# Token-major fp32 weight products on one Trainium2 core: 512 moving columns over two half-k units, in place of 256 columns over one unit

## The diff under test

The products `bv`, `br`, `out`, `xv` and `xw` go to a new form. A unit is now 512 rows by 512 columns of the weight; two units (the halves of k) fill two banks, one for each token tile, so a unit has 24 matmuls with 512 moving columns in place of 48 with 256. `bk` and all feature-major products stay. For `out` and `xw` the order is: first half of k for both column halves, then second half of k for both. ScalarE copies `bv` and `br` once both of their units are done, by token tile; the copy of `br` comes after those of `cum` and `end`. The last two heads' values of cross attention are copied by token tile, and the second tile by head (`xv_tile`, `xv_head`), after the rounding that stood ahead of them; the output product of head 2, `xo`, now waits for the copy of its head. The residual and its statistics go by 512 columns and token tile.

```diff
@@ plan_dense
-        p.unit((l, "bv", 0))
+        p.unit((l, "bv", 0), n=2)
...
-        p.unit((l, "bv", 1))
+        p.unit((l, "bv", 1), n=0)
... (br alike)
-        for n in range(4):
-            p.unit((l, "out", n))
+        for h in range(2):
+            for m in range(2):
+                p.unit((l, "out", m, h), n=0 if h else 2)
... (xw alike)
-        p.unit((l, "xv", 2))
+        p.unit((l, "xv", 1, 0), n=2)
         p.step((l, "xs", 3))
         p.step((l, "xp", 2))
         p.step((l, "xo", 1))
-        p.unit((l, "xv", 3))
+        p.unit((l, "xv", 1, 1), n=0)
@@ source
+        def half_rows(w, l, c0, half):
+            return w[l, 512 * half:512 * half + 512, c0:c0 + 512].rearrange("(k p) n -> p k n", p=P)
@@ scalar
-                def xattn_v(n):
-                    ready((l, "xv", n))
-                    done(act.activation(xv[:, :, 256 * n:256 * n + 256], pb((l, "xv", n))[:, :], ACT.Copy), (l, "xv", n))
+                def xattn_v(m):
+                    key = (l, "xv", m, 0)
+                    cols = slice(512 * m, 512 * m + 512)
+                    if m:
+                        round_until(dense.before[(l, "xv", 1, 1)] + SPLIT)
+                        act.wait_ge(xv_tile, l + 1)
+                    else:
+                        ready((l, "xv", m, 1))
+                    done(act.activation(xv[:, 0, cols], pb(key, 0)[:, :], ACT.Copy), key, 0)
+                    if m:
+                        act.wait_ge(*product((l, "xv", 1, 1)))
+                        act.activation(xv[:, 1, 512:768], pb(key, 1)[:, 0:256], ACT.Copy).then_inc(xv_head, 1)
+                        done(act.activation(xv[:, 1, 768:1024], pb(key, 1)[:, 256:512], ACT.Copy), key, 1)
+                    else:
+                        done(act.activation(xv[:, 1, cols], pb(key, 1)[:, :], ACT.Copy), key, 1)
...
                 xattn_scores(2)
                 xattn_probT(1)
-                xattn_v(2)
                 xattn_scores(3)
                 xattn_probT(2)
-                xattn_v(3)
+                xattn_v(1)
                 xattn_probT(3)
@@ vector
+            def add_residual(l, name, nth, ahead):
+
+                for m in range(2):
+                    key = (l, name, m, 0)
+                    cols = slice(512 * m, 512 * m + 512)
+                    rest_until(dense.before[(l, name, m, 1)] + (ahead if m else SPLIT))
+                    for i in range(TT):
+                        if i == 0:
+                            dve.wait_ge(tile_done, 2 * nth + m + 1)
+                        else:
+                            dve.wait_ge(*product((l, name, m, 1)))
+                        done(dve.scalar_tensor_tensor(out=x[:, i, cols], in0=x[:, i, cols], scalar=ALPHA,
+                                                      in1=pb(key, i)[:, :], op0=ALU.mult, op1=ALU.add), key, i)
+                        b, n = dense.bank[key][i]
+                        dve.wait_ge(drained[b], n + 1)
+                        ins = dve.bn_stats(stats[:, i, m, :], x[:, i, cols])
                 link(ins)
...
-                for n in range(4):
-                    add_residual((l, "xw", n), n, ahead=1 if n == 3 else SPLIT)
-                layer_norm(3 * l + 1, 4)
+                add_residual(l, "xw", 2 * l + 1, 1)
+                layer_norm(3 * l + 1, 2)
@@ tensor
+            def token_form_half(key, first, a_hi, a_lo, before_tile=None, first_tile=None):
+
+                half = key[-1]
+                hi, lo = (w.rearrange("p (k n) -> p k n", k=4) for w in begin(key))
+                for i in range(TT):
+                    dst = pb(first, i)[:, :]
+                    for k in range(4):
+                        kk = 4 * half + k
+                        toks = slice(P * i, P * i + P)
+                        if before_tile and i == 0 and k % 2 == 0:
+                            before_tile(kk // 2)
+                        last = product3(dst, a_hi[:, kk, toks], a_lo[:, kk, toks], hi[:, k, :], lo[:, k, :],
+                                        kk == 0, kk == KD - 1)
+                    if first_tile is not None and half and i == 0:
+                        last.then_inc(first_tile, 1)
+                last.then_inc(unit_done, 1)
...
-                    after((l, "xv", h))
+                    after((l, "xv", h // 2, 0), 0)
+                    if h == 2:
+                        pe.wait_ge(xv_head, l + 1)
+                    else:
+                        after((l, "xv", h // 2, 0), 1)
...
-                for n in range(4):
-                    token_form((l, "xw", n), xoT_hi, xoT_lo, (lambda h: after((l, "xo", h))) if n == 0 else None)
+                for h in range(2):
+                    for m in range(2):
+                        token_form_half((l, "xw", m, h), (l, "xw", m, 0), xoT_hi, xoT_lo,
+                                        (lambda k: after((l, "xo", k))) if m == 0 else None, tile_done)
```

More of the change, by code:

```diff
@@ L117, in plan_dense @@
         p.unit((l, "q", 1))
-        p.unit((l, "bv", 0))
+        p.unit((l, "bv", 0), n=2)
         for c in range(NC):
             p.step((l, "scores", c))
-        p.unit((l, "bv", 1))
+        p.unit((l, "bv", 1), n=0)
         p.step((l, "z"))
         p.unit((l, "bq"))
-        p.unit((l, "br", 0))
+        p.unit((l, "br", 0), n=2)
         p.step((l, "cum"))
         p.step((l, "end"))
-        p.unit((l, "br", 1))
+        p.unit((l, "br", 1), n=0)
         for c in range(NC):
@@ L156, in plan_dense @@
             p.step(("xT", l, 1, i), rounded=True)
-        p.unit((l, "xv", 0))
-        p.unit((l, "xv", 1))
+        p.unit((l, "xv", 0, 0), n=2)
+        p.unit((l, "xv", 0, 1), n=0)
         p.unit((l, "xq", 0))
@@ L176, in plan_dense @@
         p.step((l, "xo", 3))
-        for n in range(4):
-            p.unit((l, "xw", n))
+        for h in range(2):
+            for m in range(2):
+                p.unit((l, "xw", m, h), n=0 if h else 2)
         if l == 0:
@@ L434, in hybrid_layers @@
         ffn_done = sem("ffn_done")
+        tile_done = sem("tile_done")
+        xv_tile = sem("xv_tile")
+        xv_head = sem("xv_head")
         merged_ready = sem("merged_ready")
@@ L487, in source @@
                 return feature_tile(w_in, l, C_BK if name == "bk" else C_BQ)
-            cols = {"bv": C_BV, "br": C_BR, "cc": C_CC, "ch": C_CH, "cb": C_CB}
+            if name in ("bv", "br"):
+                return half_rows(w_in, l, C_BV if name == "bv" else C_BR, key[2])
+            cols = {"cc": C_CC, "ch": C_CH, "cb": C_CB}
             if name in cols:
@@ L500, in source @@
             if name == "out":
-                return feature_tile(t["w_out"], l, 256 * key[2])
-            if name in ("xk", "xv"):
-                return feature_tile(t["w_xkv"], l, 256 * key[2] + (D if name == "xv" else 0))
+                return half_rows(t["w_out"], l, 512 * key[2], key[3])
+            if name == "xv":
+                return half_rows(t["w_xkv"], l, D + 512 * key[2], key[3])
+            if name == "xk":
+                return feature_tile(t["w_xkv"], l, 256 * key[2])
             if name == "xq":
@@ L506, in source @@
             if name == "xw":
-                return feature_tile(t["w_xo"], l, 256 * key[2])
+                return half_rows(t["w_xo"], l, 512 * key[2], key[3])
             if name == "fg":
@@ L572, in expert @@
                     elif prev is None and i == RAW:
-                        sp.wait_ge(*product((1, "xw", 3)))
+                        sp.wait_ge(*product((1, "xw", 1, 1)))
                     else:
@@ L674, in _ @@
                 if l == 0:
-                    pool.wait_ge(*product((l, "xw", 3)))
+                    pool.wait_ge(*product((l, "xw", 1, 1)))
                     pool.wait_ge(gained, 1)
@@ L764, in _ @@
                                         scale=CHUNK ** -0.5), (l, "q", n))
-                ready((l, "bv", 0))
+                ready((l, "bv", 1))
                 if l:
                     act.wait_ge(gained, 3)
-                done(act.activation(bv[:, :, 0:256], pb((l, "bv", 0))[:, :], ACT.Copy), (l, "bv", 0))
-                ready((l, "bv", 1))
-                done(act.activation(bv[:, :, 256:512], pb((l, "bv", 1))[:, :], ACT.Copy), (l, "bv", 1))
+                for i in range(TT):
+                    done(act.activation(bv[:, i, :], pb((l, "bv", 0), i)[:, :], ACT.Copy), (l, "bv", 0), i)
                 ready((l, "z"))
@@ L781, in _ @@
                 act.activation(sk[:, :, :], sk[:, :, :], ACT.Exp).then_inc(expd, 1)
[L782 to L787, removed]
                 ready((l, "cum"))
@@ L792, in _ @@
                 act.activation(dec[:, :, :], pb((l, "end"))[:, 0:2 * NC], ACT.Exp).then_inc(decay_ready, 1)
-                branch_gate(1)
+                ready((l, "br", 1))
+                for i in range(TT):
+                    done(act.activation(br[:, i, :], pb((l, "br", 0), i)[:, :], ACT.Silu), (l, "br", 0), i)
                 for c in range(NC):
@@ L822, in _ @@
```

(48 more changed lines are left out.)

## The program it belongs to

```python
for l in range(DEPTH):                                   # DEPTH = 2
    h = hybrid_mixer(x, w_in[l], ...)                    # ends with: merged @ w_out
    x = layer_norm(alpha * x + h, ln1_g[l], ln1_b[l])
    h = cross_attention(x, mem, w_xq[l], w_xkv[l], w_xo[l])
    x = layer_norm(alpha * x + h, ln2_g[l], ln2_b[l])
    h = swiglu(...) if l % 2 == 0 else moe_swiglu(...)
    x = layer_norm(alpha * x + h, ln3_g[l], ln3_b[l])

def hybrid_mixer(x, w_in, ...):
    (aq, ak, av, bq, bk, bv, br, blr, cb, cc, ch, gate) = jnp.split(x @ w_in, IN_OFFSETS, axis=-1)
    ...                                                  # three branches, gated and summed to merged
    return merged @ w_out

def cross_attention(x, mem, w_q, w_kv, w_o):             # 4 heads of 256
    q = (x @ w_q).reshape(B, S, X_HEADS, X_HEAD_DIM)
    k, v = jnp.split((mem @ w_kv).reshape(B, M, 2, X_HEADS, X_HEAD_DIM), 2, axis=2)
    ...
    o = jnp.einsum('bhsm,bmhd->bshd', softmax(s), v)
    return o.reshape(...) @ w_o
```

## Where the time went without the edit

| | |
|---|---|
| median of 3 runs | 1961.87 us (1961.24 to 1964.51) |
| profiled execution | 1961.42 us, span 1959.6 us |
| PE busy | 1907.7 us, 97% |
| DVE busy | 1465.2 us, 75% |
| ACT busy | 1132.7 us, 58% |
| share of PE in the chain that ended last | 90% |
| mean DMA rate | 262 GB/s; 360 or so in the expert stage |

### Its profile

One profiled execution on the slowest core, in us unless ns is written; L12 is line 12 of the kernel. 1 busy time (PEld: TensorE's weight loads), 2 busy tenths in 40 slices (PEclk: granted clock), 3 DMA queues, 4 the chain that ended last, 5 costly groups with the idle time before them and its releaser, 6 DMA issues.

```text
span 1959.6 us, 29346 instructions
## 1 busy us (share of the span) xinstructions
PE 1907.7 (97%) x11642; PEld 1706.4 (87%) x11642; DVE 1465.2 (75%) x1214; ACT 1132.7 (58%) x907; POOL 27.8 (1%) x47
## 2 busy tenths in 40 slices
PE   7999999999999999998999999999999999999997
PEld 7999999999889999998778888888888888888885
DVE  4685665565457856664798988989988899888896
ACT  4634354433336344443676776767767677676774
POOL 3000000000000000000000000000000000000000
PEclk9999999999989999999899999999999999999998
DMA  9655554556554465543699999999999999999993
GB/s 261 207 172 182 189 184 135 172 181 207 183 156 155 145 209 181 194 152 107 241 346 342 353 370 340 358 351 352 370 341 361 351 349 367 343 365 350 353 363 125
DMA packets 298137, 512.55 MB, mean 262 GB/s; under 512 B 25144, under 2 KB 142312, under 8 KB 298048
## 3 DMA queue, kind: packets, MB, share of 16 engines
q1 hardware_dynamic: 294448, 501.25, 73.6%
q0 software_dynamic: 3200, 9.83, 1.6%
q10 hardware_dynamic: 400, 0.20, 0.0%
HBM read 509.80 MB, written 1.44 MB: 261 GB/s over the span
## 4 chain that ended last, share of the span: by engine, by line
PE 90%; DVE 5%; ACT 2%; issue 2%; DMA 0%; PEld 0%; DVEq 0%; SPq 0%; PEldq 0%; ACTq 0%
PE bank L1579 28%; PE bank L1581 27%; PE bank L1580 27%; PE bank L1894 2%; DVE w_lo L1355 2%; ACT w_hi L896 1%; PE bank L1946 1%; DVE acc L1499 1%; PE bank L1794 1%; PE bank L1815 1%; DMA raw<-w_in 0%; PE bank L1639 0%; DVE eh L1490 0%; PE bank L1684 0%; PE bank L1730 0%
## 5 line engine op out<-in xcount | busy, mean ns | idle before, releaser
L1355 DVE TENSOR_TENSOR w_lo<-raw,w_hi 128x2048 fp32r<-128x2048 f32 x288 | 652.5, 2288 | 78.4 <-ACT w_hi L896 76.3
L896 ACT ACTIVATE w_hi<-raw 128x2048 fp32r<-128x2048 f32 x288 | 550.6, 1917 | 99.9 <-PE bank L1581 99.4
L982 DVE TENSOR_TENSOR w_lo<-raw,w_hi 128x2048 fp32r<-128x2048 f32 (+1 forms) x141 | 320.8, 2277 | 304.3 <-ACT w_hi L706 303.2
L706 ACT ACTIVATE w_hi<-raw 128x2048 fp32r<-128x2048 f32 (+1 forms) x141 | 268.2, 1904 | 452.4 <-PE bank L1581 434.2
L1579 PE MATMUL bank<-w_hi,xe_hi 128*128 128x512 f32 x896 | 355.7, 397 | 5.4 <-DVE w_lo L1355 4.4
L1581 PE MATMUL bank<-w_hi,xe_lo 128*128 128x512 f32 x896 | 350.0, 391 | 0.0
L1580 PE MATMUL bank<-w_lo,xe_hi 128*128 128x512 f32 x896 | 349.5, 390 | 0.0
L1579 PE MATMUL bank<-xT_hi,w_hi 128*128 128x256 f32 x1200 | 344.3, 287 | 2.3 <-DVE xT_lo L999 2.1
L1580 PE MATMUL bank<-xT_lo,w_hi 128*128 128x256 f32 x1200 | 340.8, 284 | 0.0
L1581 PE MATMUL bank<-xT_hi,w_lo 128*128 128x256 f32 x1200 | 340.8, 284 | 0.0
L1579 PEld LDWEIGHTS bank<-xT_hi,w_hi 128*128 128x128 f32 x1200 | 231.7, 193 | 6.2 <-issue 5.2
(11 more groups left out here) (325 smaller groups left out, 2608.2 us busy)
## 6 DMA issues: line engine op xcount, KB each, us to landing
raw<-w_e_gu SPq DMA_DIRECT2D x192, 1024.0 KB, 7.4
raw<-w_e_d SPq DMA_DIRECT2D x96, 1024.0 KB, 7.4
raw<-w_in SPq DMA_DIRECT2D x50, 1024.0 KB, 5.0
raw_more<-w_e_gu SPq DMA_DIRECT2D x32, 1024.0 KB, 7.3
raw<-w_ff_gu SPq DMA_DIRECT2D x22, 1024.0 KB, 5.1
raw<-w_xkv SPq DMA_DIRECT2D x16, 1024.0 KB, 5.5
raw_more<-w_e_d SPq DMA_DIRECT2D x16, 1024.0 KB, 7.4
raw<-w_ff_d SPq DMA_DIRECT2D x11, 1024.0 KB, 4.8
```

The source lines that it names most:

```text
L706: act.activation(w_hi[:, u % SPLIT, 0:f], raw[:, u % RAW, 0:f], ACT.Copy).then_inc(hi_ready, 1)
L896: act.activation(w_hi[:, u % SPLIT, :], place, ACT.Copy).then_inc(hi_ready, 1)
L982: dve.tensor_tensor(w_lo[:, u % SPLIT, 0:f], raw[:, u % RAW, 0:f], w_hi[:, u % SPLIT, 0:f].bitcast(F32), ALU.subtract).then_inc(lo_ready, 1)
L1355: dve.tensor_tensor(w_lo[:, u % SPLIT, :], expert_raw(i)[1], w_hi[:, u % SPLIT, :].bitcast(F32), ALU.subtract).then_inc(lo_ready, 1)
```

## Timing with the edit

The kernel needs nearly the same time, 0.4% less.

The changed kernel takes 1955.3 us (median of 6 runs, 1954.92 to 1955.44), the kernel before 1962.07 us beside it (1961.24 to 1964.59). The ratio is 0.996, with a 95% interval of 0.9949 to 0.9971: faster, by 6.8 us between the medians. The profiled span went from 1959.6 to 1953.5 us.

A forecast was written before the change was run, and what follows sets the result against it. The prediction took TensorE to set the pace where the change acts, with 90% of the chain that ended last. Its terms, -10 - 3.0 + 3.6 + 1.4 = -8 us, gave 1954 us, between 1949 and 1958.5 us.

The forecast's parts named there:

- The units: 32 token-major units in two layers: each goes from 5.76 to 5.43 us on TensorE's path, about -10 us in all.
- The wait for the last merged tiles: TensorE's wait of 1.5 us in each layer falls two units later, on the second half of k, and vanishes: -3.0 us.
- The last values of cross attention: Head 2's output product waits for ScalarE's rounding and copies; both products end about 1.8 us later in each layer: +3.6 us.
- The residual behind `xw` of layer 0: VectorE reaches the last half about 1.7 us after the last unit; the extra `xk` unit hides most: +1.4 us.
- The bigger stalls that were feared: Bigger copies and later residuals stall TensorE at more places than two, about 5 us per layer, leaving 1963 us; slower: chance 0.03.

## Review

### Why the prediction held, and which step was mis-sized

The main cause of the outcome, 6.8 us less, is the width of the matmuls. A matmul with 256 columns starts every 0.120 us and one with 512 every 0.227 us, so two narrow ones cost 0.013 us more than the wide one. With everything else of the change kept and each wide matmul made as two narrow ones, the kernel took 1963.2 us, no less than the 1962.1 us before the change. Its trace has 9.6 us more than the changed kernel in the 32 units of the new form; a higher clock in cross attention (3.4 us less) and a longer routing stage (1.4 us more), neither of them edited, make the difference to the 7.9 us between the medians. Against the kernel before the change, the 32 token-major units give 9.7 us: 0.29 us each for `out` (21.87 us for four, against 23.04 us for the work alone before), the same within 0.05 us for the others. The other effects add up to a loss of 3.5 us: the wait for the merged tiles went (3.7 us less), the last values of cross attention came later, with a low clock for the products behind them (6.5 us more), and so did a residual (0.7 us more).

The prediction said 1954 us, 8 us of gain, and 1955.3 us was measured. Term by term:

- **The units, forecast -10 us: held, at -9.7 us.** The working is slightly off: 24 steps of 0.226 us are 5.42 us, which makes 0.34 us for each unit and 10.8 us in all, and 0.32 us was written. The gain was read from the steps at either width, not from the duration of a matmul (0.28 and 0.39 us), which would have given far more. The Trainium skill, on its page "TensorE: Matmul & The Clock Gate", section "Wait — 56ns, not 53.3ns?", states a start-to-start time of the columns at 2.4 GHz plus about 2.5 ns for back-to-back matmuls. By that figure the whole gain would be an estimated 32 x 24 x 2.5 ns = 1.9 us. The trace of these rounded fp32 matmuls disagrees: 256 columns are 106.7 ns at 2.4 GHz and the step is 120 ns, 512 are 213.3 ns and the step is 227 ns, so about 13 ns are fixed, and the measurement decides.
- **The wait for the last merged tiles, forecast -3.0 us: a little more, -3.7 us.** The waits view has 1.5 us for each layer, but the stretch of `out` before the change was 1.84 us longer than its four units, since the first steps of `out` and those behind the wait were slower too (0.20 and 0.23 us in place of 0.12). With 256 columns in the new order the stretch was still 1.77 us shorter than before, so this gain belongs to the halves of k and not to the width.
- **The last values of cross attention, forecast +3.6 us: the direction was right, the size was not, +6.5 us.** This is the step that missed: it took the two output products to be as long as before. From the end of the last value unit to the first product of the output projection it was 4.85 us before and 8.10 us after, in each layer. The wait itself was foreseen well: head 2's product started 3.07 us behind the unit, behind 1.91 us of rounding and the copies, and 3.1 us had been reckoned (341.0 us, with the unit's end at 337.9 us). What was left out is the clock. Behind a gap of 2.47 us the granted clock of the next 4.9 us was 0.65, and two products that take 3.34 us at full clock took 5.03 us: 1.69 us in each layer, 3.4 us in all. Without it the term would have been 2 x 1.56 = +3.1 us, where +3.6 us was forecast.
- **The residual behind `xw` of layer 0, forecast +1.4 us: +0.7 us.** VectorE reached the second column half 1.62 us behind the last `xw` unit (at 364.96 us, the unit's end at 363.34 us), where 1.7 us had been reckoned, so this part held. From there it took 2.7 us to the end of the statistics and 2.0 us more to the first half of the normalized columns, with which the transposes can begin, and the extra key unit hid 5.76 us of the whole. The prediction gives no working from its 1.7 us to its 1.4 us; of these later pieces something was put too long, or the hidden part too short. With the column halves finished one after the other that 0.7 us went away.

These four sum to -6.2 us, and the spans differ by 6.1 us. Some 0.7 us more before the first transposes of the local values, and changes of under 1 us in routing and in the experts, which the change doesn't touch, nearly cancel. So the forecast of the whole came closer than its worst term: of the 2.9 us by which that one missed, 1.4 us were hidden by two misses of 0.7 us to the other side, which is luck. The bigger stalls that were feared, some 5 us in each layer at places beyond the two that were priced, did not come: no other stretch of a layer lost more than 0.7 us.

What the missed step cost is shown from the other side. With the copies of the last values and probabilities moved ahead of the rounding, and nothing else altered, the wait and the low clock were gone in both layers, the stretch from the last value unit to the output projection fell to 4.07 us, and the kernel took 1948.65 us, 6.65 us less than the changed kernel and about as much again as the change itself had gained.

What stays open is when a gap of 2.5 us brings the lower clock. It did so in both layers of the changed kernel's profile, in neither layer with narrow matmuls, and in layer 1 only with the column halves in order: 3 of 6 gaps of the same length. Without a gap of that length (the kernel before, where TensorE waits 0.91 us here, the one with the copies moved, the one with the gap filled) it came in 0 of 6. So a gap seems to be needed and not to be enough. With the gap filled by five matmuls that nobody needs the kernel took 1952.98 us, 2.3 us less, which can't be put down to the filling with certainty. Nor did the clock fall at the same moment: in the three cases it fell about 1.3, 0.5 and 0.2 us after the products behind the gap had begun. The Trainium skill's page "TensorE: Matmul & The Clock Gate", section "What's actually happening", says that the chip's look at TensorE's activity runs freely and doesn't start with the kernel, so that the same work can meet it at another phase; the differing outcomes of equal gaps and the differing moments of the fall agree with that, but no run here varied the phase alone.

### What to carry to other kernels

Where matmuls run back to back, take the cost of one from the step between starts, at both sizes, and multiply the difference by the count: here about 0.013 us for each of 768 pairs merged made the 9.7 us that the width gained. Merging results into larger pieces also moves their copies, so ask of each one what stands ahead of it in its engine's list: a 1.9 us rounding, of a unit that TensorE came to only some 17 us later, stood ahead of copies that TensorE waited for, and swapping them gained about as much as the change. Price a new gap on TensorE with the slower matmuls that may follow it, not with its length alone.

### What the runs showed of the hardware

- A matmul of rounded fp32 operands with 128 rows, each with a weight load of its own, costs its columns at 2.4 GHz plus some 13 ns from start to start, at 256 columns (120 ns) and at 512 (227 ns) alike.
- Gaps of 2.47 us ahead of the same instructions were followed by a granted clock of 0.65 to 0.66, over 4.9 to 5.0 us, in three cases, and by 1.00 in three others. At 1.00 the two heads' products took 3.34 us, at 0.65 5.03 us.
- Five matmuls that nobody needs, 2.3 us of them in such a gap, cost nothing: the kernel with them took 1952.98 us, the one without 1955.3 us.
- The same untouched stage, the routing, took 18.58 us at a granted clock of 0.55 in one kernel's traced execution and 20.31 us at 0.50 in another's.
